# First tap of the depthwise convolution made by GpSimd instead of VectorE

## Chip, cores and metric

One Trainium2 chip, all 8 cores, each core working on its own two of the 16 sequences, with no traffic between cores. The metric is the device time in microseconds of the slowest core for one execution of the whole program. The lower it is, the better.

## What is computed

A hybrid decoder block: RMSNorm, one combined input projection, sparse attention on one group of heads and a gated delta rule on the other, an output projection, and a SwiGLU. The change lies in what comes ahead of the delta rule: a causal depthwise convolution of 4 taps over 1536 channels, and a SiLU.

```
def causal_depthwise_conv(x, w):          # w: 4 taps, one set per channel
    return lax.conv_general_dilated(x, w[:, None, :], window_strides=(1,),
        padding=[(GDN_CONV - 1, 0)], ..., feature_group_count=x.shape[-1])

def gdn_mixer(qkv, z, b, a, conv_w, a_log, dt_bias, norm_g):
    qkv = jax.nn.silu(causal_depthwise_conv(qkv, conv_w))
    q, k, v = jnp.split(qkv, 3, axis=-1)
    q = l2norm(...); k = l2norm(...)
    ...
```

Sequence length is 2048, the model width 1024, and q, k and v of the delta rule are 512 channels each.

## The kernel before

Every engine runs its own hand-written program. For each of the two sequences (s = 0, 1) all of them go through the same stages: norm, proj, gproj, mix (attention and delta rule interleaved), out, ffn. Between stages each engine waits until all the others have ended the stage. Within a stage engines wait for named events: `sig.up(event)` counts one up when an instruction ends, `sig.wait_ge(e, event)` makes engine `e` wait until that event has been counted, and `sig.wait_ge(e)` without an event makes it wait for the last event that had been counted on that signal when the line was written down. A wait that an earlier wait of the same engine already implies is left out.

The change is in the stage gproj, which produces the delta rule's q, k, v and z. Channels are on the partitions, time along the free axis. The work is cut into 64 tiles of 128 channels x 512 steps, n = 4*cg + tb: group `cg` of 128 channels (12 of q, k, v and 4 of z), `tb` the quarter of the sequence. For a tile below 48:

- TensorE (`pe_gproj`): 8 matmuls of 512 columns into one of 6 PSUM banks, event ("p", n). From tile 34 on it also transposes the value tile n-2 (4 matmuls of 128 columns) behind tile n, which needs the SiLU of tile n-2.
- ScalarE (`act_gproj`): `copy_x(n+1)` copies the next tile from PSUM to `xbuf` (515 columns, two buffers, the tile in 3 to 514), event ("x", n+1), once conv(n-1) and halo(n) are counted. Then it waits for ("conv", n) and does the SiLU of tile n out of `acc` (two buffers), event ("silu", n).
- GpSimd (`pool_gproj`): puts the last three columns of the tile before (or zeros) into columns 0 to 2 of `xbuf`, event ("halo", n), once conv(n-2) and x(n-1) are counted. After each group of four tiles it issues the load of a later weight tile.
- VectorE (`dve_gproj`): four passes over the tile. The first, a `tensor_scalar` (line 395), writes xbuf times the first tap's weight into `acc`; the other three, each a `scalar_tensor_tensor` (line 399), add a shifted xbuf times its tap's weight to `acc`. Each of the three waits for the pass before. Event ("conv", n) is the last. From tile 34 on it copies a transposed value tile out of PSUM (line 796) behind its passes.

After 48 tiles, GpSimd squares the q and k tiles (`s_gsqb`, 32 tiles); its program reaches the first two of these while VectorE is at the last convolution tiles. TensorE sums them, ScalarE makes the inverse root (`s_glnb`), and VectorE multiplies (`s_gq`). Tiles 48 to 63 (z) need TensorE and ScalarE alone.

Helpers hide the callers in the profile: line 385 is any matmul, 388 any activation, 391 any `tensor_tensor`, 395 any `tensor_scalar`, 399 any `scalar_tensor_tensor`.

Of the kernel before, what the change touches and what calls it, by code (L numbers as in the profile page):

```python
# [11 lines left out]
ALU = mybir.AluOpType  # L12
# [133 lines left out]
def build_program(tables, learning):  # L146
# [4 lines left out]
    def sig(name):  # L151
        return Sig(nc, name, tables)
# [56 lines left out]
    convw = sb("convw", [128, 12, 4], F32)  # L209
# [75 lines left out]
    xbuf = [al(f"xbuf{i}", [128, 515], F32) for i in range(2)]  # L285
    acc = [al(f"acc{i}", [128, 512], F32) for i in range(2)]
# [69 lines left out]
    g_pe, g_act, g_dve, g_pool = sig("gproj_pe"), sig("gproj_act"), sig("gproj_dve"), sig("gproj_pool")  # L356
# [33 lines left out]
    def tt(e, out, in0, in1, op):  # L390
        return e.tensor_tensor(out=out, in0=in0, in1=in1, op=op)  # L391

    def ts(e, out, in0, s1, s2, op0, op1=None):
        if op1 is None:
            return e.tensor_scalar(out=out, in0=in0, scalar1=s1, scalar2=None, op0=op0)  # L395
        return e.tensor_scalar(out=out, in0=in0, scalar1=s1, scalar2=s2, op0=op0, op1=op1)

    def stt(e, out, in0, scalar, in1, op0, op1):
        return e.scalar_tensor_tensor(out=out, in0=in0, scalar=scalar, in1=in1, op0=op0, op1=op1)  # L399
# [115 lines left out]
    def pool_load_gwb(e, s, w):  # L515
        if w >= 4:
            g_pe.wait_ge(e, ("p", s, 4 * (w - 4) + 3))
        e.dma_start(out=gwb[w % 4][:], in_=wfm_d[w]).then_inc(*gwb_in[w % 4].up((s, w), 16))
# [190 lines left out]
    def pool_gproj(e, s):  # L709
        p_pool.wait_ge(e)  # L710
        for cg in range(12):
            for tb in range(4):
                n = 4 * cg + tb
                b = tb % 2
                if n >= 2:
                    g_dve.wait_ge(e, ("conv", s, n - 2))
                if tb == 0:
                    e.memset(xbuf[b][:, 0:3], 0.0).then_inc(*g_pool.up(("halo", s, n)))
                else:
                    g_act.wait_ge(e, ("x", s, n - 1))  # L720
                    e.tensor_copy(out=xbuf[b][:, 0:3], in_=xbuf[1 - b][:, 512:515]).then_inc(*g_pool.up(("halo", s, n)))
            if cg + 4 < 16:
                pool_load_gwb(e, s, cg + 4)
        for it in range(32):
            src = gq[:, it // 4, (it % 4) * 512:(it % 4 + 1) * 512]
            g_act.wait_ge(e, ("silu", s, it))
            if it >= 2:
                g_pe.wait_ge(e, ("sumsq", s, it - 2))
            tt(e, sqb[it % 2][:], src, src, ALU.mult).then_inc(*g_pool.up(("sq", s, it)))
# [63 lines left out]
    def dve_gproj(e, s):  # L793
        def vtok_copy(n):
            g_pe.wait_ge(e, ("vT", s, n))
            e.tensor_copy(out=vtok[:, (n % 4) * 4:(n % 4) * 4 + 4, n // 4 - 8, :],
                          in_=psb[6 + n % 2][:, 0:512].rearrange("p (a b) -> p a b", a=4)).then_inc(*g_dve.up(("vtok", s, n)))

        for n in range(48):
            cg, b = n // 4, n % 2  # L800
            g_act.wait_ge(e, ("x", s, n))
            g_pool.wait_ge(e, ("halo", s, n))
            if n >= 2:
                g_act.wait_ge(e, ("silu", s, n - 2))
            ts(e, acc[b][:], xbuf[b][:, 0:512], convw[:, cg, 0:1], None, ALU.mult).then_inc(*g_dve.up("tap0"))
            for tap in (1, 2, 3):
                g_dve.wait_ge(e)
                stt(e, acc[b][:], xbuf[b][:, tap:tap + 512], convw[:, cg, tap:tap + 1], acc[b][:], ALU.mult, ALU.add).then_inc(
                    *g_dve.up(("conv", s, n) if tap == 3 else "tap"))
            if n >= 34:  # L810
                vtok_copy(n - 2)
        vtok_copy(46)
        vtok_copy(47)
        for it in range(32):
            src = gq[:, it // 4, (it % 4) * 512:(it % 4 + 1) * 512]
            g_act.wait_ge(e, ("rs", s, it))
            g_pool.wait_ge(e, ("sq", s, it))
            tt(e, src, src, lnb[it % 2][:], ALU.mult).then_inc(*g_dve.up(("l2", s, it)))
# [40 lines left out]
    for half in range(2 * NSLOT * (NT + 1)):  # L859
        upto = min(sum(cols), sum(cols) * (half + 1) / (2 * (NSLOT * (NT + 1) - 9)))  # L860
        n = 0
# [701 lines left out]
    def dve_program(e):  # L1563
        dve_consts(e)
        for s in range(NSEQ):
            dve_norm(e, s)
            barrier(e, "dve", ("norm", s))
            dve_proj(e, s)
            barrier(e, "dve", ("proj", s))
            dve_gproj(e, s)  # L1570
            barrier(e, "dve", ("gproj", s))
            mixers(e, s, dve_attn, dve_pre, dve_scan)
            barrier(e, "dve", ("mix", s))
            dve_out(e, s)
            barrier(e, "dve", ("out", s))
            dve_ffn(e, s)
            barrier(e, "dve", ("ffn", s))

    def pool_program(e):
        const_in.wait_ge(e, "all")  # L1580
        for s in range(NSEQ):
            pool_load_proj(e, s)
            barrier(e, "pool", ("norm", s))
            pool_proj(e, s)
            barrier(e, "pool", ("proj", s))
            pool_gproj(e, s)
            barrier(e, "pool", ("gproj", s))
            pool_state0(e, s)
            mixers(e, s, pool_attn, pool_pre, pool_scan)
            barrier(e, "pool", ("mix", s))  # L1590
            pool_out(e, s)
            barrier(e, "pool", ("out", s))
            pool_ffn(e, s)
            barrier(e, "pool", ("ffn", s))
# [136 lines left out]
```

## Time and profile before

| | us |
|---|---|
| Median of three executions | 3165.75 |
| The three | 3159.5, 3165.75, 3341.76 |
| The profiled execution | 3158.28 |
| Its span on the slowest core (core 3) | 3156.7 |
| Spans of the eight cores | 3133.4 to 3156.7 |
| Granted TensorE clock, mean of each core | 0.883 to 0.891 |
| Busy: TensorE / VectorE / ScalarE / GpSimd | 2436.0 / 1540.2 / 1405.1 / 631.3 |

The span runs from the first to the last instruction on the core; the execution's own time is 1.6 us longer. A busy time is a sum over the whole program, whose stages have different limits, so it says little about one stage. The profile's rows tell, for an instruction, how long its engine had been idle before it and what ended that idle time.

### The profile page before, as it was taken

To read this page: it belongs to the slowest core of one execution; us is meant where nothing else is said; L and a number is where in the kernel's file an instruction comes from. 1 tells how busy PE (TensorE), PEld (TensorE's weight loads), DVE (VectorE), ACT (ScalarE), POOL (GpSimd) and SP (SyncE) were. 2 spreads that over 40 slices of the span, in tenths; PEclk is the share of its full clock that TensorE was granted. 3 is DMA by queue.
4 is the path that set the end of the run, shared out by engine and by line. 5 is a ranking of instruction groups with operands and counts; after the bars stand their busy time and mean duration, and the time that the engine had idled before them with its cause. 6 is when DMAs were issued, how large, how long until landed. Compare 5 with 4: busy or idle time off the path is not lost.

```text
span 3156.7 us, 53569 instructions; the slowest of 8 cores (3133.4 to 3156.7 us)
## 1 busy us (share of the span) xinstructions
PE 2436.0 (77%) x17524; PEld 1356.5 (43%) x17524; DVE 1540.2 (49%) x2939; ACT 1405.1 (45%) x3052; POOL 631.3 (20%) x831
## 2 busy tenths in 40 slices
PE   2985657777776689999929756577777766999997
PEld 1532235555554344444415322355555542444443
DVE  4468566665654422222245785666656544112112
ACT  3533556676775211121146335566767742112111
POOL 0201432322323011011011115222232330110100
PEclk9988767887897999999959887788888978999999
DMA  8001000000001944344270110000000039443432
GB/s 195 1 14 21 7 4 2 5 8 5 5 5 35 243 100 74 100 87 67 87 178 1 17 21 4 5 5 5 5 5 5 5 74 241 76 79 103 82 51 93
DMA packets 65692, 167.54 MB, mean 53 GB/s; under 512 B 8976, under 2 KB 9104, under 8 KB 64656
## 3 DMA queue, kind: packets, MB, share of 16 engines
q0 software_dynamic: 40176, 77.85, 16.0%
q1 hardware_dynamic: 25248, 86.27, 8.1%
q8 instruction: 149, 2.44, 0.3%
q14 instruction: 119, 0.97, 0.1%
HBM read 208.37 MB, written 33.55 MB: 77 GB/s over the span
## 4 chain that ended last, share of the span: by engine, by line
PE 53%; DVE 18%; issue 10%; ACT 8%; DMA 8%; POOL 1%; DVEq 1%; SPq 0%; ACTq 0%; POOLq 0%
PE ps L385 52%; DMA s_oxt<-x 5%; DVE s_gacc L399 5%; ACT s_PT L388 3%; DMA s_xt<-x 2%; ACT s_junk L388 2%; DVE s_gacc L395 1%; DVE s_sm L391 1%; DVE s_gM L391 1%; ACT s_glnb L388 1%; DVEq L58 1%; DVE s_gY L1182 1%; DVE s_Sst L391 1%; DVE s_gSbf L391 1%; POOL s_gsqb L391 1%
## 5 line engine op out<-in xcount | busy, mean ns | idle before, releaser
L388 ACT ACTIVATE s_PT<-ps 128x512 bf16<-128x512 f32 (+3 forms) x1152 | 541.5, 498 | 245.7 <-PE ps L385 234.4
L385 PE MATMUL ps<-s_hT,s_fwgu 128*128 128x512 bf16 x2816 | 613.2, 381 | 4.0 <-DVE s_hT L391 2.0
L385 PE MATMUL ps<-s_QK 96*128 96x512 bf16 (+3 forms) x1088 | 396.9, 369 | 139.5 <-ACT s_PT L388 131.7
L385 PEld LDWEIGHTS ps<-s_hT,s_fwgu 128*128 128x128 bf16 x2816 | 276.6, 98 | 339.8 <-issue 10.8
L391 DVE TENSOR_TENSOR s_factT<-ps,s_fsgt 128x512 bf16<-128x512 f32 x176 | 121.7, 692 | 487.5 <-PE ps L385 480.0
L385 PE MATMUL ps<-s_Vtok,s_PT 128*128 128x65 bf16 x3296 | 302.1, 206 | 33.4 <-DVE s_onsa L391 26.2
L388 ACT ACTIVATE s_fsgt<-ps 128x512 bf16<-128x512 f32 x176 | 105.1, 597 | 485.8 <-PE ps L385 485.8
L385 PE MATMUL ps<-s_fwd,s_factT 128*128 128x512 bf16 x1408 | 304.5, 379 | 0.0
L385 PEld LDWEIGHTS ps<-s_Vtok,s_PT 128*128 128x128 bf16 x3296 | 237.1, 107 | 143.6 <-issue 84.6
L385 PE MATMUL ps<-s_hT,s_gwb 128*128 128x512 bf16 x1024 | 245.8, 393 | 50.4 <-ACT s_gxbuf L388 44.5
L399 DVE SCALAR_TENSOR_TENSOR s_gacc<-s_gxbuf,s_convw,s_gacc 128x512 f32<-128x512 f32 x288 | 221.1, 768 | 30.1
L1348 POOL DMA_DIRECT2D s_fwgu<-wg x88 | 46.7, 530 | 820.7 <-PE ps L385 814.8
L385 PEld LDWEIGHTS ps<-s_fwd,s_factT 128*128 128x128 bf16 x1408 | 137.7, 98 | 166.2
L385 PE MATMUL ps<-s_cbf 128*128 128x128 bf16 (+1 forms) x768 | 197.5, 258 | 0.0
L385 PEld LDWEIGHTS ps<-s_QK 96*128 96x128 bf16 x1088 | 113.7, 105 | 188.2 <-issue 174.8
L391 POOL TENSOR_TENSOR s_onsa<-s_onsa,s_tmpo 128x256 f32<-128x256 f32 x128 | 92.5, 723 | 495.3 <-DVE s_tmpo L391 495.0
L385 PEld LDWEIGHTS ps<-s_hT,s_gwb 128*128 128x128 bf16 x1024 | 99.1, 101 | 181.3 <-issue 84.3
L388 ACT ACTIVATE s_fjunk<-s_fx3t 128x1024 bf16<-128x1024 f32 x32 | 33.8, 1057 | 255.2 <-DVE s_fx3t L391 255.2
L391 DVE TENSOR_TENSOR s_gM<-ps,s_gM 128x512 bf16<-128x512 f32 x160 | 109.9, 687 | 39.0 <-PE ps L385 35.7
L385 PE MATMUL ps<-s_wqk,s_hT 128*128 128x512 bf16 x512 | 119.1, 387 | 3.4 <-DVE s_hT L391 3.4
L499 PE MATMUL ps<-s_cbf,s_hn 128*128 128x128 bf16 x256 | 32.4, 306 | 115.3 <-DVE s_hn L395 115.3
L391 DVE TENSOR_TENSOR s_fx3t<-ps,s_fx2t 128x512 f32<-128x512 f32 x64 | 44.2, 691 | 157.8 <-PE ps L385 157.8
(213 smaller groups left out, 3952.6 us busy)
## 6 DMA issues: line engine op xcount, KB each, us to landing
s_fwgu<-wg POOLq DMA_DIRECT2D x88, 256.0 KB, 4.5
s_fwgu<-wu POOLq DMA_DIRECT2D x88, 256.0 KB, 5.2
s_xt<-x SPq DMA_DIRECT2D x32, 512.0 KB, 9.0
s_oxt<-x SPq DMA_DIRECT2D x32, 512.0 KB, 24.1
x2s<-s_ox2t SPq DMA_DIRECT2D x32, 512.0 KB, 20.6
s_fx2t<-x2s SPq DMA_DIRECT2D x32, 512.0 KB, 4.0
out<-s_fx3t SPq DMA_DIRECT2D x32, 512.0 KB, 2.9
s_fwd<-wd POOLq DMA_DIRECT2D x44, 256.0 KB, 54.1
```

What stands on the lines that cost most here:

```text
L58: e.wait_ge(self.sem, v)
L385: return e.matmul(out, lhsT, rhs, start=start, stop=stop, skip_group_check=skip)
L388: return e.activation(out=out, in_=in_, func=func, **kw)
L391: return e.tensor_tensor(out=out, in0=in0, in1=in1, op=op)
L395: return e.tensor_scalar(out=out, in0=in0, scalar1=s1, scalar2=None, op0=op0)
L399: return e.scalar_tensor_tensor(out=out, in0=in0, scalar=scalar, in1=in1, op0=op0, op1=op1)
L499: t = e.transpose(psb[6 + i % 2][:, k * 128:(k + 1) * 128], n_hn[i % 2][:, k * 128:(k + 1) * 128], ident)
L1182: e.tensor_copy(out=Y[1 - l % 2][:], in_=v4(rec_bank(f"Y{l}", i))).then_inc(*r_dve.up((f"Y{l}", s, i)))
L1348: e.dma_start(out=wgu[rg][:], in_=wg_d[u % NFC]).then_inc(*wgu_in[rg].up((s, u), 16))
```

## The change

GpSimd makes the first tap's product of every tile in place of VectorE, right after it has written the tile's halo. It first waits for that tile's x, for the SiLU of tile n-2 (which reads the same `acc` buffer), and for its own halo. VectorE waits for the new event ("tap0", n) and begins at the second tap.

```
--- before.py
+++ after.py
@@ -719,6 +719,11 @@
                 else:
                     g_act.wait_ge(e, ("x", s, n - 1))
                     e.tensor_copy(out=xbuf[b][:, 0:3], in_=xbuf[1 - b][:, 512:515]).then_inc(*g_pool.up(("halo", s, n)))
+                g_act.wait_ge(e, ("x", s, n))
+                if n >= 2:
+                    g_act.wait_ge(e, ("silu", s, n - 2))
+                g_pool.wait_ge(e)
+                ts(e, acc[b][:], xbuf[b][:, 0:512], convw[:, cg, 0:1], None, ALU.mult).then_inc(*g_pool.up(("tap0", s, n)))
             if cg + 4 < 16:
                 pool_load_gwb(e, s, cg + 4)
         for it in range(32):
@@ -800,9 +805,7 @@
             cg, b = n // 4, n % 2
             g_act.wait_ge(e, ("x", s, n))
             g_pool.wait_ge(e, ("halo", s, n))
-            if n >= 2:
-                g_act.wait_ge(e, ("silu", s, n - 2))
-            ts(e, acc[b][:], xbuf[b][:, 0:512], convw[:, cg, 0:1], None, ALU.mult).then_inc(*g_dve.up("tap0"))
+            g_pool.wait_ge(e, ("tap0", s, n))
             for tap in (1, 2, 3):
                 g_dve.wait_ge(e)
                 stt(e, acc[b][:], xbuf[b][:, tap:tap + 512], convw[:, cg, tap:tap + 1], acc[b][:], ALU.mult, ALU.add).then_inc(
```

## Rows read from the trace of the kernel before

**Rows 1.** The page: busy time of the engines, and the ending chain by line.

```profile
PE 2436.0 (77%) x17524; PEld 1356.5 (43%) x17524; DVE 1540.2 (49%) x2939; ACT 1405.1 (45%) x3052; POOL 631.3 (20%) x831
...
PE ps L385 52%; DMA s_oxt<-x 5%; DVE s_gacc L399 5%; ACT s_PT L388 3%; DMA s_xt<-x 2%; ACT s_junk L388 2%; DVE s_gacc L395 1%; DVE s_sm L391 1%; DVE s_gM L391 1%; ACT s_glnb L388 1%; DVEq L58 1%; DVE s_gY L1182 1%; DVE s_Sst L391 1%; DVE s_gSbf L391 1%; POOL s_gsqb L391 1%
```

**Rows 2.** Windows: convolution and z tiles of sequence 0, convolution of sequence 1.

```profile
182.20:336.30 154.10, 100.54 (x459) 41.91 (x460) 134.69 (x207) 54.95 (x97) 19.42 (x61) 0.92 0.15 21
336.30:363.50 27.20, 26.26 (x120) 11.70 (x118) 0.42 (x1) 9.78 (x17) 0.00 (x0) 0.95 0.00 1
...
1752.00:1906.50 154.50, 100.10 (x458) 41.75 (x459) 134.92 (x209) 55.48 (x100) 19.59 (x62) 0.92 0.15 21
```

Columns of these windows: stretch and its length, then busy us and instructions of PE, PEld, DVE, ACT and POOL, the granted clock, the DMA share and GB/s.

**Rows 3.** Lines of VectorE in the stretch 182 to 338 us.

```profile
L399 DVE SCALAR_TENSOR_TENSOR s_gacc<-s_gxbuf,s_convw,s_gacc 128x512 f32<-128x512 f32 x144 | 110.5, 768 | 15.0
L395 DVE TENSOR_SCALAR s_gacc<-s_gxbuf,s_convw 128x512 f32<-128x512 f32 x48 | 23.0, 480 | 4.6 <-ACT s_gxbuf L388 4.6
```

**Rows 4.** Timeline of one steady tile; columns: start, us, then engine and instruction.

```profile
222.16 0.48 DVE L395 TENSOR_SCALAR s_gacc<-s_gxbuf,s_convw 128x512 f32<-128x512 f32 x1
222.44 0.25 POOL L721 COPY s_gxbuf<-s_gxbuf 128x3 f32<-128x3 f32 x1 [2.73 <-DVE s_gacc L399]
222.75 2.46 DVE L399 SCALAR_TENSOR_TENSOR s_gacc<-s_gxbuf,s_convw,s_gacc 128x512 f32<-128x512 f32 x3
222.88 0.58 ACT L388 ACTIVATE s_gxbuf<-ps 128x512 f32<-128x512 f32 x1
...
223.60 1.89 PE L385 MATMUL ps<-s_hT,s_gwb 128*128 128x512 bf16 x8 [1.08 <-ACT s_gxbuf L388]
...
225.13 0.48 DVE L395 TENSOR_SCALAR s_gacc<-s_gxbuf,s_convw 128x512 f32<-128x512 f32 x1
```

**Rows 5.** Timeline where the value tiles' transposes and copies begin.

```profile
289.56 0.60 ACT L388 ACTIVATE s_gxbuf<-ps 128x512 f32<-128x512 f32 x1 [1.33 <-PE ps L385]
...
290.39 0.42 DVE L796 COPY s_vtok<-ps 128x512 bf16<-128x512 bf16 x1
...
290.73 0.48 DVE L395 TENSOR_SCALAR s_gacc<-s_gxbuf,s_convw 128x512 f32<-128x512 f32 x1
...
293.69 0.42 DVE L796 COPY s_vtok<-ps 128x512 bf16<-128x512 bf16 x1
```

**Rows 6.** Timeline: a pass of VectorE beside GpSimd's squares, the only one in the sequence.

```profile
327.56 3.02 DVE L399 SCALAR_TENSOR_TENSOR s_gacc<-s_gxbuf,s_convw,s_gacc 128x512 f32<-128x512 f32 x1
...
327.98 2.04 POOL L391 TENSOR_TENSOR s_gsqb<-s_gq 128x512 bf16<-128x512 bf16 x2
```

**Rows 7.** Timeline: a halo copy that fell beside three passes of VectorE.

```profile
198.99 2.49 DVE L399 SCALAR_TENSOR_TENSOR s_gacc<-s_gxbuf,s_convw,s_gacc 128x512 f32<-128x512 f32 x3
...
199.04 0.18 POOL L721 COPY s_gxbuf<-s_gxbuf 128x3 f32<-128x3 f32 x1 [3.08 <-DVE s_gacc L395]
```

**Rows 8.** Normalisation behind the convolution: timeline of VectorE, and durations (ns min/median/max) by tile.

```profile
372.16 1.22 DVE L391 TENSOR_TENSOR s_gq<-s_gq,s_glnb 128x512 bf16<-128x512 bf16 x1 [0.23 <-ACT s_glnb L388]
...
373.61 1.22 DVE L391 TENSOR_TENSOR s_gq<-s_gq,s_glnb 128x512 bf16<-128x512 bf16 x1 [0.23 <-ACT s_glnb L388]
...
L391 DVE TENSOR_TENSOR s_gq<-s_gq,s_glnb x64: 691/1215/1565, 366.8 to 1982.3; 128x512 bf16<-128x512 bf16 x64
...
L391 POOL TENSOR_TENSOR s_gsqb<-s_gq x21: 1037/1482/1487, 328.0 to 388.7; 128x512 bf16<-128x512 bf16 x21
```

**Rows 9.** Lines of GpSimd by form: what its instructions cost.

```profile
L391 POOL TENSOR_TENSOR s_Stmp<-s_Sst,s_decS 128x512 f32<-128x512 f32 x64 | 66.6, 1041 | 85.6 <-DVE s_Sst L391 85.5
...
L391 POOL TENSOR_TENSOR s_gEA<-s_gEb,s_gMB 128x512 f32<-128x512 f32 x32 | 40.5, 1266 | 109.3 <-ACT s_gEb L388 108.3
...
L721 POOL COPY s_gxbuf<-s_gxbuf 128x3 f32<-128x3 f32 x72 | 16.5, 229 | 207.6 <-DVE s_gacc L399 196.2 <-ACT s_gxbuf L388 8.4 <-DVE s_gacc L395 3.1
...
L1313 POOL MEMSET s_Sst<- 128x512 f32 x2 | 1.0, 524 | 12.8 <-DVE s_gq L391 12.8
...
L527 POOL COPY s_vca<-s_cbf 128x32 bf16<-128x32 bf16 x4 | 0.9, 213 | 0.0
```

More of the change, by code:

```diff
@@ L721, in pool_gproj @@
                     e.tensor_copy(out=xbuf[b][:, 0:3], in_=xbuf[1 - b][:, 512:515]).then_inc(*g_pool.up(("halo", s, n)))
+                g_act.wait_ge(e, ("x", s, n))
+                if n >= 2:
+                    g_act.wait_ge(e, ("silu", s, n - 2))
+                g_pool.wait_ge(e)
+                ts(e, acc[b][:], xbuf[b][:, 0:512], convw[:, cg, 0:1], None, ALU.mult).then_inc(*g_pool.up(("tap0", s, n)))
             if cg + 4 < 16:
@@ L802, in dve_gproj @@
             g_pool.wait_ge(e, ("halo", s, n))
-            if n >= 2:
-                g_act.wait_ge(e, ("silu", s, n - 2))
-            ts(e, acc[b][:], xbuf[b][:, 0:512], convw[:, cg, 0:1], None, ALU.mult).then_inc(*g_dve.up("tap0"))
+            g_pool.wait_ge(e, ("tap0", s, n))
             for tap in (1, 2, 3):
```

## The prediction

> **What bounds the kernel now.** I read the page first. TensorE is busy 77% of the span and carries half of the ending chain, but the convolution's VectorE instructions (tile s_gacc, lines 399 and 395) stand in that chain too, with 5% and 1% [rows 1]. So there is a stretch where VectorE sets the pace. The windows find it: from 182.2 to 336.3 us VectorE is busy 134.7 of 154.1 us while TensorE is busy 100.5, ScalarE 55.0 and GpSimd 19.4; the same stretch of the second sequence takes 154.5 us. The z tiles behind it (27.2 us) are TensorE's [rows 2]. The lines of that stretch give VectorE's part: 144 passes of line 399, mean 768 ns, and 48 of line 395, 480 ns [rows 3]. Last, the timeline of one tile gives the period. The first tap starts at 222.16 and the next tile's at 225.13: 2.97 us a tile. Between them stand 0.59 us from the first tap to the second, and 2.46 us for the three adding passes [rows 4]. TensorE idles 1.08 us of each period, waiting for ScalarE to free a bank [rows 4], and ScalarE waits for VectorE. All 48 tiles of a sequence go at VectorE's pace, 96 in the program. Once the value tiles' copies join, the period is 293.69 - 290.39 = 3.30 us [rows 5]. So whatever a tile's period gains or loses counts 96 times, with no slack: nothing in this stretch can hide it, and what follows (z tiles, normalisation) starts behind it.
>
> **Part 1, what VectorE loses.** The first tap's pass and the distance to the next go: 222.16 to 222.75, 0.59 us a tile [rows 4]. But something comes back. Today the next tile's first tap does not wait for the last pass of its own engine: it starts at 225.13, while the passes that began at 222.75 with 2.46 us end at 225.21, so 0.08 us early. In the changed kernel the first instruction of a tile is the second tap, which has the loop's own wait in front of it; since the first tap no longer counts on VectorE's signal, the wait is for the last pass of the tile before. Passes with such a wait come every (2.46 - 0.75)/2 = 0.855 us, 0.75 being the length of one (the mean of 768 ns is 752 once the single pass of 3.02 us of [rows 6] is taken out; 2.46 holds three of them and two gaps of about 0.10). So the floor of a tile is 3 x 0.855 = 2.565 us and not 2.97 - 0.59 = 2.38. The most that can be gained is 2.97 - 2.565 = 0.405 us a tile, 96 x 0.405 = 39 us in all, 1.2% of the time. With a value copy in the loop the same wait moves behind the copy, and the gain is the same.
>
> **Part 2, GpSimd's new instruction.** The trace shows no `tensor_scalar` on GpSimd. Below it lies the write-only MEMSET of the same 128x512 f32, 524 ns; above it the `tensor_tensor` with two f32 inputs, 1266 ns, and one whose second input is a broadcast, 1041 ns [rows 9]. The nearest operation is the COPY, which like the new one reads one tensor and writes one. It takes 213 ns for 32 columns [rows 9] and 0.18 us for 3 columns where nothing is in its way [rows 7]; the slope of about 1 ns a column gives 0.18 + 509 x 0.97 = 0.68 us for 512 columns. I take P = 0.68 us and keep 0.52 and 1.27 as ends. The Trainium skill (GPSIMD Engine Reference, § 3.1) puts bodies of at most two operations at 1.03 cycles an element and two-input ones at 2.6, which is on the side of the low value and would leave the sum below as it is; no trace here shows it for this instruction.
>
> When does it run? Let a tile's last pass end at 0 (225.21 in the timeline; the tile before ended at 222.24). ScalarE's copy of the next x runs from 222.88 to 223.46 [rows 4], that is to 1.22 us. GpSimd starts about 0.1 later, 1.3 to 1.35. VectorE's second tap runs then from 0.10 to 0.85, the third from 0.96 to 1.71, the fourth from 1.81 to 2.56. So the new instruction is issued in the middle of a pass that reads two tensors from SBUF. If nothing stood in its way it would end at 2.0, ahead of 2.56, and VectorE would never wait for it. As a two-tile loop: (1.35 + P + 0.1 + 2.565)/2 = 2.35 us at P = 0.68 and 2.53 at 1.04, both under 2.565.
>
> **Part 3, the two engines get in each other's way.** The trace shows this twice. One adding pass took 3.02 us instead of 0.75, and inside it GpSimd ran two squares back to back, 2.04 us, at their undisturbed length [rows 6]: the pass stood still, 2.27 us more for 2.04 us of GpSimd. Behind the convolution, where GpSimd's squares run beside VectorE's two-input multiplies, the multiply takes 1.215 us (undisturbed 0.691) and the square 1.482 (undisturbed 1.037), and one of each ends every 373.61 - 372.16 = 1.45 us [rows 8]. Back to back they would take 0.69 + 1.04 = 1.73. So the pair is serialised but for 0.28 us, in which one's start lies beside the other's work.
>
> I price the new instruction by the second case, as it is steady and has one instruction of each. Put between two passes it makes 0.75 + P + 0.75 - 0.28 = 1.22 + P from the start of the one to the end of the other, where there are 0.855 + 0.75 = 1.605 now: d = P - 0.385 is added to the tile. With P = 0.68 that is 0.295 us, with 0.52 0.14, with 1.04 0.655, with 1.27 0.885. The period becomes 2.565 + 0.295 = 2.86 us, 0.11 under 2.97. Times 96: 10.6 us gained. The break-even is P = 0.79.
>
> The first case priced per instruction (2.27/2 = 1.13 us for one of 1.04) would be d = P + 0.09 = 0.77 and a period of 3.34, the upper end for P = 0.68. I take the lower because that pass met GpSimd already at work and two instructions in a row, with no turn for VectorE between them.
>
> The Trainium skill states the rule (SBUF — State Buffer, § Who interferes with whom): a VectorE instruction with two SBUF inputs and a GpSimd instruction that reads SBUF exclude each other, and the second to issue blocks fully until the first finishes. That speaks against this change. The trace agrees on the exclusion [rows 6], but its 1.45 us for the pair is less than the 1.73 that whole instructions in turn would make [rows 8]; what the rule would give here is the second rival below.
>
> **Smaller parts.** The halo copy stays, but now meets a two-input pass and not the first tap. Beside passes one such copy took 0.18 us and the three passes 2.49 instead of 2.46 [rows 7]: 0.03 us a tile at most, 3 us, which I leave in the range. The first tile of each sequence waits for its first tap about 0.3 us longer. Where the transposes begin, x of tile 35 comes late, at 290.16, and its first tap started on VectorE at 290.73 [rows 5]; with a shorter period and P behind x that tile loses some 0.5 us. Together (0.3 + 0.5) x 2 = 1.6 us. GpSimd's queue: behind the new wait for x stand the next halo, which needs conv(n-1) anyway and runs at about 0.2 of the next period, and the weight load, whose own wait (TensorE past that tile) is implied by x of the same tile. The load comes at most a period later, for a tile that TensorE needs more than one group of four tiles on. The two squares that stop a pass for 2.27 us [rows 6] stay behind the last tap0, so that cost remains. TensorE has 1.89 us of matmuls in a period and idles 1.08 [rows 4]; it fits in 2.86, with 0.38 us of transposes as well.
>
> Sum: -10.6 + 1.6 = -9 us against the profiled execution's 3158.28. The undisturbed executions shown (3158.28, 3159.5, 3165.75) have a mean of 3161, so I forecast 3161 - 9 = 3152 us.
>
> **Rivals.**
>
> *No exclusion.* GpSimd slips into the parts of a pass that leave SBUF free. Period 2.565, 39 us less: 3122 + 2 = 3124. For it: between passes there is 0.10 us with nothing. Against: [rows 6, 8].
>
> *Whole instructions exclude each other.* GpSimd, issued in the third tap's pass, waits for its end at 1.71, runs 0.68 to 2.39, and only then the last pass takes its 0.75: 3.14 instead of 2.565. The period is 3.14, 0.17 over today, 96 x 0.17 = 16 us: 3179. For it: the 3.02 us row. Against: the 1.45 us pair. This is the reckoning of the Trainium skill's rule above.
>
> *VectorE keeps its turn, and the first tap becomes the last wait.* If a queued GpSimd instruction gets SBUF only when no pass of VectorE is waiting, tap0 of the next tile runs after the fourth tap has ended, while VectorE waits for it: 2.565 + 0.68 + 0.1 for the signal - about 0.1 of start already done, 3.25 to 3.35 us. That is 0.28 to 0.38 more a tile, 27 to 36 us: 3190 to 3199. It decides if GpSimd loses each handover; the pairs of [rows 8] take turns, which speaks against it, but there ScalarE leaves VectorE 0.23 us of idle time for a handover and here there is 0.10. At P = 1.04 it would be 61 to 70 us, over 2%.
>
> *GpSimd's price.* A `tensor_scalar` may cost what a `tensor_tensor` costs. With turns taken as in my forecast, P = 1.04 gives 0.25 us a tile more, 24 us: 3187; P = 1.27 gives 0.48, 46 us: 3208.
>
> That the change doesn't do what it says can be ruled out from the diff: every tile's first tap moves.
>
> **Chances.** Forecast (turns taken, P between 0.55 and 0.85) 0.40; GpSimd's price 0.18; VectorE keeps its turn 0.15; whole instructions exclude 0.14; no exclusion 0.12; 0.01 for the rest. Low end: the whole possible gain, 3161 - 39 = 3122, with 2 us for the scatter 3120. High end: VectorE keeping its turn at P = 0.68, 3199, so 3200; beyond it lie the dearer prices in the worse orders. All the cases but those stay within 2% (63 us), which is about what a measurement of this kernel can tell from no change. Faster by over 2% can't come out of at most 39 us: 0.01. Slower by over 2% needs P of 1.04 or more together with lost turns: 0.06. Within 2%: 0.93.
>
> **What would show it.** Line 395 vanishes from VectorE's s_gacc and stands with 96 on GpSimd; its median gives P, lengthened by what it is blocked. One of the three passes of a tile (I say the last) is longer than 0.75 by about 0.3; the steady period, from one tile's second tap to the next, is 2.86; the windows of the convolution shrink from 154.1 to about 149.6 us; nothing outside them moves. If VectorE's idle time is put down to GpSimd's s_gacc, VectorE lost turns or P is over 1.1. If all passes keep 0.75, there is no exclusion. The prediction is wrong if P is over 0.85 or the handover costs more than in [rows 8].

## The result and the profile after

The changed kernel takes 3180.42 to 3183.62 us where the kernel before takes 3157.21 to 3165.75 (three executions each; the medians of all five are 3183.62 and 3165.75). The ratio of the means is 1.0066, 95% interval 1.0042 to 1.009: slower by 0.7%, some 21 us, which is clear of the scatter but within 2%. I had forecast 9 us the other way, 3152 us.

Some executions of any of these kernels show a lower granted clock on the cores of a die and take some per cent longer; the times given here are those of the others, and as the changed kernel's profile is of such an execution, core 2 is read there (span 3179.2 us, granted clock 0.859), for VectorE's and GpSimd's pace alone, whose median lengths are the same to 3 ns on core 3.

First, the durations (ns min/median/max) of what writes the tile s_gacc, whole program.

```profile
L399 DVE SCALAR_TENSOR_TENSOR s_gacc<-s_gxbuf,s_convw,s_gacc x288: 750/752/2996, 199.9 to 1936.3; 128x512 f32<-128x512 f32 x144
L395 POOL TENSOR_SCALAR s_gacc<-s_gxbuf,s_convw x96: 1559/2105/2113, 198.3 to 1930.1; 128x512 f32<-128x512 f32 x96
```

Line 395 is now GpSimd's, as it should be, but it takes 1.56 us where nothing is beside it (the first tile) and 2.105 us in the steady state. The prediction had 0.68.

Next, the timeline of steady tiles, which answers to [rows 4].

```profile
216.82 2.71 DVE L399 SCALAR_TENSOR_TENSOR s_gacc<-s_gxbuf,s_convw,s_gacc 128x512 f32<-128x512 f32 x3 [0.51 <-POOL s_gxbuf L721]
216.94 0.58 ACT L388 ACTIVATE s_gxbuf<-ps 128x512 f32<-128x512 f32 x1
217.75 2.11 POOL L395 TENSOR_SCALAR s_gacc<-s_gxbuf,s_convw 128x512 f32<-128x512 f32 x1 [0.97 <-ACT s_gxbuf L388]
219.62 0.63 ACT L388 ACTIVATE s_gq<-s_gacc 128x512 bf16<-128x512 f32 x1 [2.10 <-DVE s_gacc L399]
219.81 0.18 POOL L721 COPY s_gxbuf<-s_gxbuf 128x3 f32<-128x3 f32 x1
220.03 2.70 DVE L399 SCALAR_TENSOR_TENSOR s_gacc<-s_gxbuf,s_convw,s_gacc 128x512 f32<-128x512 f32 x3 [0.50 <-POOL s_gxbuf L721]
...
223.24 2.71 DVE L399 SCALAR_TENSOR_TENSOR s_gacc<-s_gxbuf,s_convw,s_gacc 128x512 f32<-128x512 f32 x3 [0.51 <-POOL s_gacc L395]
```

Between the rows above stand these two single passes, the second and third of the tile that starts at 216.82.

```profile
217.68 0.75 DVE L399 SCALAR_TENSOR_TENSOR s_gacc<-s_gxbuf,s_convw,s_gacc 128x512 f32<-128x512 f32 x1
218.53 0.99 DVE L399 SCALAR_TENSOR_TENSOR s_gacc<-s_gxbuf,s_convw,s_gacc 128x512 f32<-128x512 f32 x1
```

The period is 220.03 - 216.82 = 3.21 us, against 2.97 before. The three passes take 2.71 instead of 2.46: the last of them is 0.99 instead of 0.75 long, so it loses about 0.25 to GpSimd. The product in turn starts 0.07 us after the second pass and takes 0.55 more than where it is alone. Ahead of them VectorE now idles 0.5 us. The releaser shown changes between s_gxbuf and s_gacc, because the next tile's halo copy overlaps the end of the product. By the program VectorE waits for the product and not for that copy: the product ends at 217.75 + 2.11 = 219.86, and the passes start at 220.03.

The chain that sets the pace goes over two tiles, because there are two buffers. Passes end (216.82 - 0.51 = 216.31); the next x is copied 1.21 us later (217.52), since ScalarE first does a SiLU of 0.63 us and the copy itself takes 0.58; GpSimd starts 0.23 later; the product takes 2.11; 0.17 to VectorE; the passes take 2.71. This makes 1.21 + 0.23 + 2.11 + 0.17 + 2.71 = 6.43 us for two tiles, twice 3.21. With the product at the 1.56 us that it takes alone the same sum gives 2.94 (an estimate from these rows), about level with the 2.97 before. On this reckoning the 0.55 us that the product itself loses beside the passes is what makes the change a loss.

With the value copies, where the period was 3.30 [rows 5], it is the same 3.21, a small gain.

```profile
346.05 2.70 DVE L399 SCALAR_TENSOR_TENSOR s_gacc<-s_gxbuf,s_convw,s_gacc 128x512 f32<-128x512 f32 x3 [0.17 <-POOL s_gxbuf L721]
348.68 0.41 DVE L801 COPY s_vtok<-ps 128x512 bf16<-128x512 bf16 x1
349.26 2.71 DVE L399 SCALAR_TENSOR_TENSOR s_gacc<-s_gxbuf,s_convw,s_gacc 128x512 f32<-128x512 f32 x3 [0.17 <-POOL s_gxbuf L721]
...
352.46 4.71 DVE L399 SCALAR_TENSOR_TENSOR s_gacc<-s_gxbuf,s_convw,s_gacc 128x512 f32<-128x512 f32 x3 [0.17 <-DVE s_vtok L801]
...
193.57 0.10 POOL L718 MEMSET s_gxbuf<- 128x3 f32 x1 [98.58 <-DVE s_nbeta L395]
```

The stage begins for GpSimd with the MEMSET at 193.57 and its last passes end at 352.46 + 4.71 = 357.17: 163.6 us. Before, from its MEMSET at 182.07 to the end of the last passes at 335.58, it took 153.5. That is 10.1 us in the first sequence; the second takes 163.2 against 153.3, and both together make 20 of the measured 21. (On the other cores of this execution a sequence takes 162.1 to 166.0 us, before 153.3 to 153.7.) Of the 10.1, 34 tiles with 0.24 make 8.2 and 14 value tiles with -0.09 make -1.3; 1.3 is the first tile (the passes begin 6.4 us after the MEMSET and not 5.1); the last 1.9 are in the remaining tiles, among them the one whose x comes late [rows 5], and were not told apart. The two squares behind the last product still hold up one pass: the three passes of that tile take 4.71 us, and 4.73 before.

### The profile page after: what moved, and what is told of

Same layout as the page of the kernel before. It is cut to its first block, busy times and chain, and to the rows that moved or that the text cites. A ratio compares the mean times of both kernels' runs of the same rounds, so it can differ in the third digit from the quotient of the medians.

```text
span 3273.2 us, 53628 instructions; the slowest of 8 cores (3179.2 to 3273.2 us)
## 1 busy us (share of the span) xinstructions
PE 2547.0 (78%) x17368; PEld 1396.1 (43%) x17524; DVE 1523.8 (47%) x2843; ACT 1406.8 (43%) x3052; POOL 818.8 (25%) x927
## 4 chain that ended last, share of the span: by engine, by line
PE 55%; DVE 15%; issue 9%; ACT 9%; DMA 6%; POOL 4%; DVEq 1%; SPq 0%; ACTq 0%; POOLq 0%
PE ps L385 53%; DVE s_gacc L399 4%; DMA s_oxt<-x 4%; ACT s_PT L388 3%; POOL s_gacc L395 3%; DMA s_xt<-x 2%; ACT s_junk L388 2%; DVE s_sm L391 1%; DVE s_gM L391 1%; POOL s_gsqb L391 1%; DVE s_gY L1185 1%; ACT s_glnb L388 1%; ACT s_gxbuf L388 1%; DVE s_Sst L391 1%; DVE s_gSbf L391 1%
## 5 line engine op out<-in xcount | busy, mean ns | idle before, releaser
L385 PE MATMUL ps<-s_hT,s_fwgu 128*128 128x512 bf16 x2760 | 668.4, 407 | 7.9 <-DMA x2s<-s_ox2t 4.0
L385 PE MATMUL ps<-s_QK 96*128 96x512 bf16 (+3 forms) x1088 | 405.2, 377 | 135.8 <-ACT s_PT L388 127.9
L385 PEld LDWEIGHTS ps<-s_hT,s_fwgu 128*128 128x128 bf16 x2816 | 290.4, 103 | 385.0 <-issue 205.0
L385 PE MATMUL ps<-s_fwd,s_factT 128*128 128x512 bf16 x1380 | 334.5, 407 | 1.9
L399 DVE SCALAR_TENSOR_TENSOR s_gacc<-s_gxbuf,s_convw,s_gacc 128x512 f32<-128x512 f32 x288 | 242.1, 841 | 77.1 <-POOL s_gxbuf L721 37.1
L385 PEld LDWEIGHTS ps<-s_fwd,s_factT 128*128 128x128 bf16 x1408 | 145.2, 103 | 190.6 <-issue 104.7
L395 POOL TENSOR_SCALAR s_gacc<-s_gxbuf,s_convw 128x512 f32<-128x512 f32 x96 | 196.0, 2042 | 94.2 <-ACT s_gxbuf L388 83.7
```

Of the source, the lines that this page charges most:

```text
L385: return e.matmul(out, lhsT, rhs, start=start, stop=stop, skip_group_check=skip)
```

## Experiments

Two theories were set against each other. Theory A: the new instruction is long, and the loop over two tiles binds, so VectorE waits for the product. Theory B: the exclusion of the two engines costs, whatever the length of the product. The kernel before took 3156.74 us beside experiments 1 to 4 and 3152.88 to 3162.02 beside 9 to 11; beside 5 to 8 it has no such time, so these are read by their periods.

**1. VectorE's three passes alone.** The kernel before without the first tap.

```
+        for b in range(2):
+            e.memset(acc[b][:], 0.0).then_inc(*g_dve.up("z"))      # once a sequence
...
-            ts(e, acc[b][:], xbuf[b][:, 0:512], convw[:, cg, 0:1], None, ALU.mult).then_inc(*g_dve.up("tap0"))
```

> The first tap's product is left out on both engines (acc is set to zero once a sequence and then keeps what it holds), so this is VectorE's three passes alone. Both theories: a period of 3 x 0.855 = 2.565 us and no wait for GpSimd, 0.405 us a tile under the kernel before, 39 us in all, about 3122 us (ratio 0.988). If the period comes out at 2.38 instead, the wait ahead of the second tap costs nothing and the gain is 57 us. If it stays near 2.97, something other than VectorE sets the pace.

Measured: 3111.46, 3112.86 and 3126.2 us, 30 to 45 us under the kernel before. The passes run without a gap; GpSimd has only the halo to do.

```profile
214.88 11.02 DVE L399 SCALAR_TENSOR_TENSOR s_gacc<-s_gxbuf,s_convw,s_gacc 128x512 f32<-128x512 f32 x13
...
218.40 0.71 POOL L721 COPY s_gxbuf<-s_gxbuf 128x3 f32<-128x3 f32 x1 [2.54 <-DVE s_gacc L399]
...
220.96 0.71 POOL L721 COPY s_gxbuf<-s_gxbuf 128x3 f32<-128x3 f32 x1 [1.86 <-DVE s_gacc L399]
```

Thirteen passes in 11.02 us: twelve distances of 0.855 and one pass of 0.75 are 11.01. The floor of the prediction, 2.565 us a tile, is right (the halos are 2.56 apart). The price shows on GpSimd: the three-column copy takes 0.71 us, where it took 0.18 to 0.25 before. It is issued 0.09 us after a pass has started and ends 0.05 us behind that pass.

**2. The same product as a tensor_tensor.** The edits of 2, 3, 5, 6, 7, 10 and 11 are made to the changed kernel; each line ends as before, in its `.then_inc(...)`.

```
-ts(e, acc[b][:], xbuf[b][:, 0:512], convw[:, cg, 0:1], None, ALU.mult)...
+tt(e, acc[b][:], xbuf[b][:, 0:512], convw[:, cg, 0:1].to_broadcast([128, 512]), ALU.mult)...
```

> GpSimd makes the same product with a tensor_tensor whose second input is the weight broadcast along the tile. Theory A (the new instruction is dear, 1.56 us undisturbed and 2.11 beside VectorE, and a loop over two tiles binds: x copied, first tap, three passes): the loop is (1.20 + 0.23 + P + 0.17 + 2.71)/2, with P = 1.04 undisturbed and about 1.5 to 1.6 beside VectorE 2.9 to 2.95 us a tile, so level with the kernel before or up to 7 us faster, and 25 us faster than the changed kernel. Theory B (the exclusion of the two engines costs, whatever the length): VectorE still loses about what it loses now, and the period stays at 3.2, no faster than the changed kernel.

Measured: 3175.56, 3176.21, 3179.13 and, the profiled one, 3191.7 us. Tile s_gacc and the timeline, with the pass that follows the product's start by itself:

```profile
L391 POOL TENSOR_TENSOR s_gacc<-s_gxbuf,s_convw x96: 1033/1200/1547, 201.2 to 1932.5; 128x512 f32<-128x512 f32 x96
...
214.67 11.68 DVE L399 SCALAR_TENSOR_TENSOR s_gacc<-s_gxbuf,s_convw,s_gacc 128x512 f32<-128x512 f32 x11
...
217.43 1.20 POOL L391 TENSOR_TENSOR s_gacc<-s_gxbuf,s_convw 128x512 f32<-128x512 f32 x1 [1.10 <-ACT s_gxbuf L388]
217.83 1.34 DVE L399 SCALAR_TENSOR_TENSOR s_gacc<-s_gxbuf,s_convw,s_gacc 128x512 f32<-128x512 f32 x1
...
220.59 1.20 POOL L391 TENSOR_TENSOR s_gacc<-s_gxbuf,s_convw 128x512 f32<-128x512 f32 x1 [1.10 <-ACT s_gxbuf L388]
```

Theory A had failed here, and B was right: the instruction is shorter than the tensor_scalar by a third, 1.03 us alone, and yet the period is 220.59 - 217.43 = 3.16. VectorE is never idle in it; it runs without a gap but stretched, 11.68 us for eleven passes where alone they take 10 x 0.855 + 0.75 = 9.30. It loses 0.595 us a tile, all in one pass of 1.34. So the two forms of one product are slow for two different reasons.

**3. Three buffers, to break the loop over two tiles.**

```
-    xbuf = [... for i in range(2)]          # acc likewise, b = n % 2
+    xbuf = [... for i in range(3)]          # acc likewise, b = n % 3, waits on tile n - 3
-            if n + 1 < 48:
-                copy_x(n + 1)
+            if n + 2 < 34:
+                copy_x(n + 2)
             g_dve.wait_ge(e, ("conv", s, n))
             ... SiLU of tile n
+            if 34 <= n + 2 < 48:
+                copy_x(n + 2)
```

> The changed kernel with three buffers for xbuf and acc, and ScalarE's copy of x(n+2) issued ahead of the SiLU of tile n for tiles below 34. The first tap can then run up to a tile earlier, which breaks the two-tile loop; nothing else changes. Theory A: in tiles below 34 the period falls from 3.21 to what VectorE needs, 2.71 + 0.11 = 2.82 us, 34 x 0.39 x 2 = 27 us under the changed kernel, some 6 us under the one before. Theory B: the passes lose to GpSimd what they lose now and more, the period stays at 3.1 to 3.2.

The cuts show the main lines: the halo reads from the buffer of tile n - 1, and the waits for a free buffer move from tile n - 2 to n - 3.

Measured: 3149.85 to 3151.18 us in four executions, 31 us under the changed kernel and some 6 us under the one before.

```profile
L395 POOL TENSOR_SCALAR s_gacc<-s_gxbuf,s_convw x96: 1562/2072/2121, 184.6 to 1886.6; 128x512 f32<-128x512 f32 x96
...
214.50 11.98 DVE L399 SCALAR_TENSOR_TENSOR s_gacc<-s_gxbuf,s_convw,s_gacc 128x512 f32<-128x512 f32 x13
...
220.23 2.07 POOL L395 TENSOR_SCALAR s_gacc<-s_gxbuf,s_convw 128x512 f32<-128x512 f32 x1 [0.17 <-POOL s_gxbuf L721]
...
223.04 2.07 POOL L395 TENSOR_SCALAR s_gacc<-s_gxbuf,s_convw 128x512 f32<-128x512 f32 x1 [0.17 <-POOL s_gxbuf L721]
...
306.15 2.70 DVE L399 SCALAR_TENSOR_TENSOR s_gacc<-s_gxbuf,s_convw,s_gacc 128x512 f32<-128x512 f32 x3 [0.17 <-POOL s_gxbuf L721]
309.36 2.71 DVE L399 SCALAR_TENSOR_TENSOR s_gacc<-s_gxbuf,s_convw,s_gacc 128x512 f32<-128x512 f32 x3 [0.17 <-POOL s_gxbuf L721]
```

GpSimd's product is as long as in the changed kernel, but its starts are 223.04 - 220.23 = 2.81 us apart, and VectorE has no idle time: 2.565 + 0.245. In the value tiles, where ScalarE's order kept the loop, the period stays at 309.36 - 306.15 = 3.21. This is what theory A forecast (2.82). The exclusion costs VectorE 0.25 us a tile, the wait for the product the other 0.40 that lie between 2.81 and 3.21.

**4 and 9. One tap on ScalarE.** The kernel before, edited. ScalarE, idle for half of the stage, makes the tap that needs no halo and has its input in PSUM.

```
             act(e, xbuf[b][:, 3:515], ps[n % 6][:], AF.Copy).then_inc(*g_act.up(("x", s, n)))
+            if n >= 2:
+                g_act.wait_ge(e, ("silu", s, n - 2))
+            act(e, acc[b][:], ps[n % 6][:], AF.Copy, scale=convw[:, n // 4, 3:4]).then_inc(*g_act.up(("tap3", s, n)))
...
-            for tap in (1, 2, 3):
+            g_act.wait_ge(e, ("tap3", s, n))
+            for tap in (2, 1, 0):
```

> ScalarE makes one tap's product: the fourth tap, whose input is the unshifted tile in PSUM, with the weight as the activation's scale, right behind its copy of x; VectorE adds the third, second and first. The sum is taken in another order. Nothing then stands on the SBUF interface that VectorE and GpSimd share. Theory A and B: the period is VectorE's 2.565 us, about 3122 us, 39 us under the kernel before; ScalarE is busy 0.63 + 0.58 + 0.60 = 1.8 us of it. Rival: ScalarE's chain from the end of a tile's passes to the next tile's product (0.10 + 0.63 + 0.58 + 0.60, about 1.9 us) does not end ahead of VectorE's 2.56, or the product waits for the SiLU, and VectorE waits for it: 2.8 or more.

> The kernel of the fourth experiment once more, for an interval. Its undisturbed executions were 3120.4 to 3124.5 us beside 3156.7 to 3165.8 of the kernel before: a ratio of 0.988 is expected, within 0.985 to 0.991.

Measured: 3120.4 to 3124.51 us in the fourth and 3114.65 to 3121.97 in the ninth; in the ninth the ratio to the kernel before is 0.9878, interval 0.9861 to 0.9895. It is the fastest kernel of the study that computes all four taps. Its timeline, on core 2:

```profile
214.36 10.16 DVE L399 SCALAR_TENSOR_TENSOR s_gacc<-s_gxbuf,s_convw,s_gacc 128x512 f32<-128x512 f32 x12
...
216.91 0.63 ACT L388 ACTIVATE s_gq<-s_gacc 128x512 bf16<-128x512 f32 x1 [0.87 <-DVE s_gacc L399]
...
217.45 0.58 ACT L388 ACTIVATE s_gxbuf<-ps 128x512 f32<-128x512 f32 x1
217.92 0.68 ACT L388 ACTIVATE s_gacc<-ps,s_convw 128x512 f32<-128x512 f32 x1
219.47 0.63 ACT L388 ACTIVATE s_gq<-s_gacc 128x512 bf16<-128x512 f32 x1 [0.87 <-DVE s_gacc L399]
```

Twelve passes in 10.16 us have lost nothing (11 x 0.855 + 0.75 = 10.16), the period is 219.47 - 216.91 = 2.56, and ScalarE still idles 0.87 us of each.

**5. A constant in place of the weight.** The first tap is multiplied by 0.5 and not by its weight.

```
-ts(e, acc[b][:], xbuf[b][:, 0:512], convw[:, cg, 0:1], None, ALU.mult)...
+ts(e, acc[b][:], xbuf[b][:, 0:512], 0.5, None, ALU.mult)...
```

> The changed kernel with the constant 0.5 in place of the first tap's weight, so the instruction carries its scalar with it and reads none per partition. If the per-partition weight is what makes it dear, the undisturbed length (the shortest, at the first tile of a sequence) falls from 1.56 us to 0.7 to 1.0 and the period goes under 2.97. If it stays at 1.56, the arithmetic loop of the instruction is what it costs, and period and time are those of the changed kernel (3.21 us, about 3181).

Measured: 3166.13 us, period 219.28 - 216.15 = 3.13.

```profile
L395 POOL TENSOR_SCALAR s_gacc<-s_gxbuf x96: 1487/2032/2042, 185.7 to 1907.7; 128x512 f32<-128x512 f32 x96
...
216.15 2.62 DVE L399 SCALAR_TENSOR_TENSOR s_gacc<-s_gxbuf,s_convw,s_gacc 128x512 f32<-128x512 f32 x3 [0.51 <-POOL s_gxbuf L721]
219.28 2.62 DVE L399 SCALAR_TENSOR_TENSOR s_gacc<-s_gxbuf,s_convw,s_gacc 128x512 f32<-128x512 f32 x3 [0.51 <-POOL s_gxbuf L721]
```

The per-partition weight accounts for 0.07 us of 1.56; 1.49 remain without it. The loop gives (1.21 + 0.23 + 2.03 + 0.17 + 2.62)/2 = 3.13, again the measured period.

**6. A copy in place of the product.** The operation from whose rows the prediction priced the new one. It leaves out the first tap's weight.

```
-ts(e, acc[b][:], xbuf[b][:, 0:512], convw[:, cg, 0:1], None, ALU.mult)...
+e.tensor_copy(out=acc[b][:], in_=xbuf[b][:, 0:512])...
```

> The changed kernel with a GpSimd copy of the tile in place of the product (the first tap's weight is left out). It is the row from which the prediction took its price: one f32 read, one write. Undisturbed it should take 0.68 us; the two-tile loop is then (1.20 + 0.23 + 0.9 + 0.17 + 2.71)/2 = 2.6 and does not bind, VectorE loses 0.25 to 0.30, the period is 2.82 to 2.86, about 3150 us. If the copy too takes 1.5 us, the slope between 3 and 32 columns was no guide and the period is 3.2.

Measured: 3132.34 us, one execution.

```profile
L726 POOL COPY s_gacc<-s_gxbuf x96: 609/784/1129, 186.7 to 1875.5; 128x512 f32<-128x512 f32 x96
...
219.67 0.78 POOL L726 COPY s_gacc<-s_gxbuf 128x512 f32<-128x512 f32 x1 [1.18 <-ACT s_gxbuf L388]
...
222.39 0.78 POOL L726 COPY s_gacc<-s_gxbuf 128x512 f32<-128x512 f32 x1 [1.08 <-ACT s_gxbuf L388]
```

The copy costs 0.61 us, so the slope between 3 and 32 columns was a fair guide to a copy. The period is 222.39 - 219.67 = 2.72: an instruction of about the length the prediction had assumed would have gained some 96 x 0.25 = 24 us. It is the step from a copy to a product that failed.

**7. A memset in place of the product.** It writes the tile and reads nothing, and leaves out the first tap.

```
-ts(e, acc[b][:], xbuf[b][:, 0:512], convw[:, cg, 0:1], None, ALU.mult)...
+e.memset(acc[b][:], 0.0)...
```

> The changed kernel with a GpSimd memset of acc in place of the product (the first tap is left out), which writes and reads nothing. If only reads exclude each other, VectorE's passes keep 0.75 us, the period is 2.565 and the time about that of the kernel without a first tap (3112 to 3122). If writes exclude as well, VectorE loses 0.14 to 0.5 us a tile: a period of 2.7 to 3.0.

Measured: 3126.54 us, one execution, 5 us over the end of what was expected; this stays open.

```profile
L726 POOL MEMSET s_gacc<- x96: 524/524/529, 187.5 to 1866.4; 128x512 f32 x96
...
218.75 0.53 POOL L726 MEMSET s_gacc<- 128x512 f32 x1 [1.17 <-ACT s_gxbuf L388]
...
221.32 0.52 POOL L726 MEMSET s_gacc<- 128x512 f32 x1 [1.07 <-ACT s_gxbuf L388]
```

The period is 221.32 - 218.75 = 2.57, VectorE's floor, and no memset was longer than 529 ns. An instruction that only writes does not get in the way of the adding passes. The Trainium skill says so too (SBUF — State Buffer, § Who interferes with whom): a two-input VectorE instruction contends with a GpSimd instruction that reads SBUF, not with one that only writes it.

**8. The product beside the kernel before.** VectorE keeps its four passes.

```
                 ... halo of tile n
+                g_act.wait_ge(e, ("x", s, n))
+                g_pool.wait_ge(e)
+                ts(e, scr[:], xbuf[b][:, 0:512], convw[:, cg, 0:1], None, ALU.mult).then_inc(...)   # scr: read by nobody
```

> The kernel before, unchanged on VectorE (four passes), with GpSimd making the same first-tap product of every tile as in the changed kernel, into a buffer that nobody reads. So nobody waits for it, except that the next halo stands behind it. What the tile's period gains over 2.97 is the price of the exclusion alone: 0.25 us (period 3.22, 24 us in all) if it costs VectorE in every tile what it costs in the changed kernel; 0 if the loss there came from the wait for the product; 0.5 or more if the undisturbed first tap, which itself kept a halo copy waiting, suffers too.

Measured: 3191.3 us, one execution. The pass lines moved by two and stand as L401 and L397.

```profile
209.00 2.81 DVE L401 SCALAR_TENSOR_TENSOR s_gacc<-s_gxbuf,s_convw,s_gacc 128x512 f32<-128x512 f32 x3
211.73 0.48 DVE L397 TENSOR_SCALAR s_gacc<-s_gxbuf,s_convw 128x512 f32<-128x512 f32 x1
212.31 2.71 DVE L401 SCALAR_TENSOR_TENSOR s_gacc<-s_gxbuf,s_convw,s_gacc 128x512 f32<-128x512 f32 x3
213.25 2.10 POOL L397 TENSOR_SCALAR s_gscr<-s_gxbuf,s_convw 128x512 f32<-128x512 f32 x1 [1.00 <-ACT s_gxbuf L390]
214.94 0.69 DVE L397 TENSOR_SCALAR s_gacc<-s_gxbuf,s_convw 128x512 f32<-128x512 f32 x1
215.74 2.80 DVE L401 SCALAR_TENSOR_TENSOR s_gacc<-s_gxbuf,s_convw,s_gacc 128x512 f32<-128x512 f32 x3
216.46 1.56 POOL L397 TENSOR_SCALAR s_gscr<-s_gxbuf,s_convw 128x512 f32<-128x512 f32 x1 [0.79 <-ACT s_gxbuf L390]
```

Two tiles take 215.74 - 209.00 = 6.74 us, 3.37 each: a loss of 0.40 a tile with nobody waiting for the product. That is more than the 0.25 expected, since VectorE's own first tap suffers as well (0.69 instead of 0.48 in every second tile) and the passes lose 0.25 to 0.35. So the product's mere presence costs VectorE time. And the product is not always longer beside the passes: issued 0.08 us into a pass (213.25) it takes 2.10 us and the next pass loses 0.24; issued 0.72 into one (216.46) it takes 1.56, as alone, and the next pass loses 0.34.

**10. The tensor_tensor with three buffers.** The edits of the second and the third experiment together.

> The tensor_tensor form with three buffers, so the two-tile loop is broken for tiles below 34 there too. In the second experiment VectorE was never idle between its passes at a period of 3.16 us, so if the exclusion alone sets that period it stays at 3.15 to 3.2 and the time at 3176 us. If the loop had a part in it, the period falls towards 2.8 to 2.9 and the time towards 3150, as it did for the tensor_scalar.

Measured: 3174.2 us, one execution; GpSimd's starts are 3.16 apart as with two buffers (212.75, 215.91, 219.08).

```profile
215.91 1.20 POOL L391 TENSOR_TENSOR s_gacc<-s_gxbuf,s_convw 128x512 f32<-128x512 f32 x1 [1.09 <-ACT s_gxbuf L388]
...
219.08 1.19 POOL L391 TENSOR_TENSOR s_gacc<-s_gxbuf,s_convw 128x512 f32<-128x512 f32 x1 [1.20 <-ACT s_gxbuf L388]
```

What cured the tensor_scalar does nothing here: not the loop, but VectorE's passes with what they lose to the exclusion set this period.

**11. Half the columns on each engine.**

```
-ts(e, acc[b][:], xbuf[b][:, 0:512], ...)                # GpSimd
+ts(e, acc[b][:, 0:256], xbuf[b][:, 0:256], ...)         # GpSimd
+ts(e, acc[b][:, 256:512], xbuf[b][:, 256:512], ...)     # VectorE, ahead of its wait for tap0
```

> The changed kernel with the first tap's product shared: GpSimd the first 256 columns, VectorE the other 256. It tells the new instruction's fixed part from its part per column. If nearly all of its 1.56 us goes with the columns (0.18 fixed), 256 of them take 0.87 us undisturbed; if there is a large fixed part, 1.1 or more. With 0.87 the two-tile loop no longer binds, and VectorE's tile is 2.97 - 0.13 + 0.2 = about 3.0: level with the kernel before.

Measured: 3145.97 us, one execution, some 10 us under the kernel before, better than the expected draw.

```profile
L395 POOL TENSOR_SCALAR s_gacc<-s_gxbuf,s_convw x96: 917/1324/1331, 186.0 to 1886.2; 128x256 f32<-128x256 f32 x96
...
213.79 2.49 DVE L399 SCALAR_TENSOR_TENSOR s_gacc<-s_gxbuf,s_convw,s_gacc 128x512 f32<-128x512 f32 x3
216.20 0.34 DVE L395 TENSOR_SCALAR s_gacc<-s_gxbuf,s_convw 128x256 f32<-128x256 f32 x1
216.65 2.49 DVE L399 SCALAR_TENSOR_TENSOR s_gacc<-s_gxbuf,s_convw,s_gacc 128x512 f32<-128x512 f32 x3
```

256 columns cost 0.92 us and 512 cost 1.56, so a column costs 2.5 ns and 0.28 us is fixed. The copy's column cost 0.85 ns ((609 - 180)/509). The product is ready in time, the passes lose 0.03, and the period is 216.65 - 213.79 = 2.86.

## Why the prediction was wrong

The stage, and that every tile's period counts 96 times: right. The convolution alone accounts for 20 of the 21 us.

The floor of 2.565 us, with the wait that comes back in front of the second tap: right, 2.56 in experiments 1, 4 and 7.

**The step that failed is the price of the new instruction.** The period was to be 2.86 us and is 3.21. P was taken as 0.68 us from the copies, with 0.52 and 1.27 as ends. It is 1.56 alone, above the upper end. The price of a copy was right (0.61), the step from a copy to a tensor_scalar was not: 2.5 ns a column against 0.85. The tensor_tensor rows, 1.04 and 1.27, were taken as an upper bound because they read two tensors; the one-input operation is dearer than both. The Trainium skill (GPSIMD Engine Reference, § 4.1) calls one-input operations on GpSimd roughly line-rate. The copy's 0.61 us for 512 columns agrees, the tensor_scalar's 1.56 does not, and the measurement decides.

**With it failed the ruling-out of the two-tile loop.** The prediction worked it out and found 2.35 to 2.53 us, under the floor, with P as it would be alone: it let VectorE lose to GpSimd in this stretch and did not let GpSimd's product lose to VectorE. With the 2.11 us that the product takes beside the passes, and their 2.71, the sum over the measured steps gives 3.21, and it binds. Experiment 3 shows it: with the loop broken and the product as long, the period is 2.81.

The exclusion was foreseen and cost about the 0.295 us that were forecast, 0.25. But that is luck, for it rests on two errors that cancel. The formula d = P - 0.385 comes near for a copy (0.22, measured 2.72 - 2.565 = 0.16) and for the tensor_tensor (0.65, measured 0.595); for the tensor_scalar with its real 1.56 it would give 1.17. So the loss does not go with the length of the instruction from one operation to the other.

Of the rivals, "GpSimd's price" came nearest: its 3.22 us a tile and 3187 us stand beside 3.21 and 3180 to 3184. But its mechanism, exclusion by an instruction of 1.04 us, is not what happened in this kernel (it is what experiment 2 shows), so its nearness is luck. "VectorE keeps its turn" had the look of the result, VectorE idle behind GpSimd's s_gacc with 3.25 to 3.35 us a tile, but GpSimd's product begins during the passes, not behind them. "No exclusion" is refuted by experiment 8. "Whole instructions exclude each other" would have the last pass begin behind the product's end; it ends at 218.53 + 0.99 = 219.52, 0.34 us ahead of the product's end at 219.86. The other half of that rival did happen: the product, issued into a pass, is held up.

The smaller parts: 1.6 us were set for the starts and the late tile, and some 6 of the 20 us are outside the steady tiles, 2.6 of them in the two first tiles, where P stands too; the rest was not told apart. The squares' collision stayed, as said. The sign that the prediction named for a P over 1.1, VectorE idle behind GpSimd, is the one that came.

Open: why a tensor_scalar of 1.56 us takes 0.25 us from VectorE, a tensor_tensor of 1.03 us 0.60, and a tensor_scalar of 256 columns 0.03. The order is that of what is read (nothing, 256 columns, 512 columns, two inputs of 512), and a copy of 0.61 us and a tensor_scalar with a constant of 1.49 take the same 0.16. So it may be the reading alone that holds VectorE up; that is argued from these rows, and no run varied the reading by itself.

## What to carry to other kernels

Before work goes from VectorE to GpSimd, price that very operation and form, beside the VectorE instructions it will meet: a copy, a tensor_scalar and a tensor_tensor of one shape differ by more than two, and in neither length nor harm does one tell the other. Then close the loop with the length that the instruction has beside them: with two buffers, a step moved to another engine gets only what is left of two periods after the copy in front and the passes behind it. If an engine with its own way to the operand is idle (here ScalarE, out of PSUM), ask it first; one tap moved there gained 1.2%.

## What the runs showed of the hardware

For 128 partitions x 512 f32 columns on GpSimd, beside VectorE's two-input passes of 0.75 us at 0.855 us. "Issued at" is how long the running pass of VectorE had been going when the GpSimd instruction started, in a steady tile.

| GpSimd instruction | alone, us | issued at | takes there | next pass of VectorE loses |
|---|---|---|---|---|
| memset | 0.524 | 0.42 | 0.524 | 0.00 |
| copy | 0.609 | 0.44 | 0.784 | 0.16 |
| tensor_tensor, second input broadcast | 1.033 | 0.45 | 1.20 | 0.59 |
| tensor_scalar, constant | 1.487 | 0.07 | 2.03 | 0.16 |
| tensor_scalar, weight per partition | 1.559 | 0.08 | 2.105 | 0.24 |
| the same, experiment 8 | 1.557 | 0.72 | 1.56 | 0.34 |
| the same, 256 columns | 0.917 | 0.22 | 1.324 | 0.03 |

Read down the columns: in every row of an instruction that reads, save the one issued at 0.72, the time issued and the lengthening add up to 0.61 to 0.63 us. So how much longer the GpSimd instruction gets in these rows is a matter of when it is issued, and not of which one it is. What the next pass loses depends on that too: 0.24 and 0.34 us beside the same instruction.

Not expected: that the one-input tensor_scalar is half as long again as the two-input tensor_tensor, and that the shorter of the two does VectorE more than twice the harm. And a three-column copy on GpSimd, issued 0.09 us into a pass, takes 0.71 us (experiments 1 and 4), where issued 0.03 us into one it takes 0.19 (experiments 2, 6 and 7), and beside the one-input first tap it took 0.25 [rows 4].
